# Weighting the expert rows in the common order of the engines

## What was changed

Each row of the experts gets a weight: 0.7 for peer_u and 1.3 for peer_v of the unit's first tile, 0.85 and 1.15 for the second, 1.0 for sample rows and the few steps at the end. The running sum of the weights, divided by its total, takes the place of the even spacing in the sort. It is used only in windows that have prompt mixers; the fourth window keeps the even spacing. The order of the rows among themselves, the order of the mixers' steps among themselves, and every instruction stay.

```diff
-            return steps, {"pool": pool, "sp": sp, "dve": dve, "act": act, "pe": pe}
+            weight = {("u", 0): 0.7, ("v", 0): 1.3, ("u", 1): 0.85, ("v", 1): 1.15}
+            weights = [weight[which, b.part] if which and not b.sample else 1.0 for which, b, _ in map(at_step, range(steps))]
+            progress = [float(p) for p in np.cumsum(weights)]
+            return steps, {"pool": pool, "sp": sp, "dve": dve, "act": act, "pe": pe}, [p / progress[-1] for p in progress]
...
-            steps, programs = experts(phases, not of_prompt) if phases else (0, {})
+            steps, programs, progress = experts(phases, not of_prompt) if phases else (0, {}, [])
...
-            times += [((n + 1) / steps, 2, "experts") for n in range(steps)]
+            times += [(progress[n] if of_prompt else (n + 1) / steps, 2, "experts") for n in range(steps)]
```

## The program it belongs to

```python
x = x + gt1 * (concat([o_a, o_b, o_c]) @ w_out)          # the mixers
h2 = rms_norm(x, norm2_g) * (1.0 + sc2) + sh2
...                                                       # idx, gate: 128 experts per token, by top-16 per head
act = gelu(einsum('nd,ned->ne', xk, u_tab[ik]))           # dot with 128 rows of peer_u
y = einsum('ne,ned->nd', gk * act, v_tab[ik])             # weighted sum of 128 rows of peer_v
x = x + gt2 * y
```

## Baseline

| | before |
|---|---|
| time, median of 3 runs | 4324.01 us (4320.08 to 4324.35) |
| the profiled execution | 4311.65 us, span 4309.9 us |
| PE / DVE / ACT / POOL busy | 60% / 58% / 15% / 53% of the span |
| gathers of peer_u, peer_v | 1056 and 1056, 1033 and 996 ns of GpSimd each |
| bytes moved by DMA | 1372.44 MB, mean 318 GB/s |

### One profiled run, no edit

How to read it: one execution, slowest core, us unless ns; L and a number is a source line. 1 busy time by engine, 2 the same in 40 slices (tenths; PEclk the granted TensorE clock), 3 DMA queues, 4 the chain that set the end, 5 groups by cost and what they waited for, 6 DMA issues and landing times. The chain is left out here.

```text
span 4309.9 us, 42888 instructions
## 1 busy us (share of the span) xinstructions
PE 2578.7 (60%) x12614; PEld 1454.0 (34%) x12614; DVE 2508.5 (58%) x5542; ACT 663.7 (15%) x1791; POOL 2290.8 (53%) x2244
## 2 busy tenths in 40 slices
PE   6963977757467656474764656676575233545374
PEld 2532564126233542162343315433551111111120
DVE  1218344668651885788278667933957786356502
ACT  1123111001133011111311111142111000000100
POOL 0017400027667656746775675666557655655465
PEclk8975988869669877696886867888787656677676
DMA  6525424649999998999999999999999999999998
GB/s 224 178 59 165 126 84 155 231 121 383 324 337 387 356 385 343 404 382 396 393 374 378 361 393 363 385 408 358 330 365 378 348 343 348 390 386 406 365 365 262
DMA packets 557825, 1372.44 MB, mean 318 GB/s; under 512 B 67034, under 2 KB 258787, under 8 KB 556396
## 3 DMA queue, kind: packets, MB, share of 16 engines
q0 software_dynamic: 306176, 1107.44, 67.2%
q1 hardware_dynamic: 232988, 245.48, 17.0%
q10 hardware_dynamic: 18432, 16.79, 1.1%
HBM read 1357.75 MB, written 11.95 MB: 318 GB/s over the span
## 5 line engine op out<-in xcount | busy, mean ns | idle before, releaser
L2528 POOL DMA_INDIRECT arena<-in_peer_u_dram,arena x1056 | 1090.9, 1033 | 1077.7 <-DVE arena L2584 441.8
L2528 POOL DMA_INDIRECT arena<-in_peer_v_dram,arena x1056 | 1052.0, 996 | 553.0 <-issue 272.3
L2584 DVE CUSTOM_DVE_ANT_0 arena<-arena,banks 128x1024 f32<-128x1024 f32 x801 | 936.1, 1215 | 58.7 <-DMA arena<-in_peer_u_dram,arena 41.4
L2694 PE MATMUL banks<-arena 128*32 128x512 f32 x4096 | 677.9, 793 | 430.7 <-DMA arena<-in_peer_v_dram,arena 425.6
L2694 PEld LDWEIGHTS banks<-arena 128*32 128x32 f32 x4096 | 146.0, 130 | 865.8 <-issue 861.4
L2584 DVE CUSTOM_DVE_ANT_0 arena<-arena 128x1024 f32<-128x1024 f32 (+1 forms) x255 | 302.3, 1223 | 181.3 <-DMA arena<-in_peer_u_dram,arena 175.6
L828 PE MATMUL banks<-arena 128*128 128x256 f32 (+1 forms) x1024 | 245.4, 401 | 26.6 <-PEq L818 26.6
L2204 POOL DMA_INDIRECT arena<-in_cache_sb_k_dram,arena x64 | 83.8, 1309 | 332.6 <-POOLq L2197 305.7
L828 PEld LDWEIGHTS banks<-arena 128*128 128x128 f32 x1024 | 203.0, 201 | 70.1 <-issue 40.1
L655 PE MATMUL banks<-arena 128*9 128x512 f32 x384 | 183.0, 634 | 33.5 <-PEq L653 19.6
L822 PE MATMUL banks<-arena 128*128 128x264 f32 (+1 forms) x768 | 173.6, 387 | 17.9 <-PEq L818 17.9
(11 more groups left out here) (361 smaller groups left out, 3806.7 us busy)
## 6 DMA issues: line engine op xcount, KB each, us to landing
arena<-in_w_in_dram SPq DMA_DIRECT2D x52, 1024.0 KB, 16.4
arena<-in_w_ada_dram SPq DMA_DIRECT2D x24, 2048.0 KB, 9.8
arena<-in_w_out_dram SPq DMA_DIRECT2D x24, 1024.0 KB, 14.6
arena<-in_peer_wq_dram SPq DMA_DIRECT2D x24, 1024.0 KB, 11.6
arena<-in_peer_u_dram,arena POOLq DMA_INDIRECT x1056, 7.9
arena<-in_peer_v_dram,arena POOLq DMA_INDIRECT x1056, 7.0
arena<-in_cache_sb_k_dram SPq DMA_DIRECT2D x128, 128.0 KB
arena<-in_cache_sb_v_dram SPq DMA_DIRECT2D x128, 128.0 KB
```

Source lines behind the costliest of these rows:

```text
L2528: pool_.indirect_dma_start(G_[g % GR][0:b.parts, :], None, tables[0 if which == "u" else 1], bass.IndirectOffsetOnAxis(ap=rows_of, axis=0) ...
L2584: vec.tensor_tensor_reduce(row, row, h, 1.0, 0.0, ALU.mult, ALU.add, b.AV[0:b.parts, n:n + 1]).then_inc(freed_by_dve, 1)
L2694: last = pe_.matmul(ps[6 + i][j * QUAD:(j + 1) * QUAD, :], DR[:, r % NDR, j, :], G_[b.of_row[4 * r + j] % GR][:, i * GBLK:(i + 1) * GBLK], ...
```

## Timing with the edit

Run time went up by 0.93%.

The kernel became slower: 4358.29 us, median of 5 runs (4350.77 to 4373.16), against 4320.08 us (4314.72 to 4324.35) in 5 runs of before; the ratio is 1.0093, 95% interval 1.0075 to 1.011. The profiled execution took 4354.22 us, with a span of 4352.4 us.

A forecast was written before the change was run, and what follows sets the result against it. GpSimd's gathers were taken to set the pace; 40 us gained beside peer_u less 10 us lost beside peer_v gave 30 us of gain, hence 4294 us, 8 times in 10 between 4235 and 4335 us.

The forecast's parts named there:

- GpSimd's gathers set the pace: In the four row stretches per unit, gathers on GpSimd pace the kernel: 1.23 us each beside peer_v, 1.43 us beside peer_u.
- the mixers' VectorE work beside peer_u is what doesn't fit: In 80 us of peer_u, 56 dot products fill 68 us of VectorE; the mixers' some 7 us no longer fit.
- 40 forecast: Gain in the peer_u stretches: half of the 80 us that a 23% cut of VectorE's 354 us wait would save.
- the mean cut of 23%: Mixers' steps taken from the peer_u stretches: 30% from the first, 15% from the second; 80 us saved if all theirs.
- the price of the steps added beside peer_v: In the peer_v stretches, the added 23% would cost 43 us by the same rule; a quarter, 10 us, was taken.
- VectorE's room: In the first peer_v stretch VectorE has room, busy only 12 of 80 us; given for counting a quarter of 43 us.
- The way to a slower kernel that the prediction named: Squeezed top-16 searches finish late in the last peer_v stretch, TensorE's stalls grow: 4357 us; chance of slower overall 0.19.
- TensorE's stalls growing by 43 us: Part of the slower case: GpSimd's waits for TensorE's rows grow by the full 43 us against the 40 us gained.
- 10 in each unit: Part of the slower case: the next unit's first rows wait for late searches, an assumed 10 us for each of three units.

## Looking back

### Why the prediction was wrong

The forecast was 30 us faster; the kernel became 38 us slower (4358.29 us, before 4320.08). The main cause: TensorE frees the rows of peer_v in the same in-order queue in which it does the mixers' steps, and mixers' steps moved beside these rows hold their buffers, so that GpSimd can't gather. In the six peer_v stretches of the three changed windows GpSimd's wait for TensorE's rows rose from 147 to 246 us, and they grew by 94 us; the six peer_u stretches shrank by 62 us, and the fourth window added 9. With TensorE taken out of the freeing of all but the first four of these rows in a stretch, the same order made the peer_v stretches 14 us shorter instead of 94 us longer.

- That GpSimd's gathers set the pace, and that the mixers' VectorE work beside peer_u is what doesn't fit, was right. 62 us were gained in the peer_u stretches, against 40 forecast. There GpSimd's wait for dot products fell from 292 to 231 us, 21%, about the mean cut of 23% that the prediction had worked out and then halved without a measurement.
- The step that failed is the price of the steps added beside peer_v: the prediction scaled TensorE's wait by the added 23%, to 43 us, and took a quarter of it, 10 us, because VectorE has room there. They cost 94 us. Two things were wrong in it. The cost was scaled from the waits that were there, as if each mixer's step cost the same wherever it stood; but with 23% more steps the wait for TensorE's rows grew by 68%. And VectorE's room was counted, when it is TensorE that frees these rows. TensorE was busy for 65 of 80 us and took the row products in between; the ring has 12 buffers, and TensorE multiplies the rows by fours. In the worst stretch (peer_v of the first tile in the third window, 31 us longer) the first four rows waited until 2814.90 us behind the end of the mixers' input projection, and GpSimd stood for 15.5 us; later TensorE stood 11.5 us at a transposition of a mixer and GpSimd for 10.1 us. Beside peer_u GpSimd hardly waits for TensorE's rows: under 5 us for the prompt's rows in the six stretches, in both kernels.
- The way to a slower kernel that the prediction named was that the top-16 searches at the end of the mixers are squeezed and the next unit's first rows wait, together with TensorE's stalls growing by 43 us. The time given for it, 4357 us, was met by luck: the loss came mostly from TensorE's stalls, and these cost 94 us rather than 43. The searches themselves came late by little: the last step of the last one began 10.7 us after the first gather of the fourth window instead of 4.1 us, and the 128 rows there took 4 us more, not 10 in each unit. With only the first tile's weights, which leave the end of the mixers at its old spacing, the kernel was still 1.0068 times as long as before. The squeezed end also adds to TensorE's waits: 29 of the 108 us by which its waits ahead of other work grew beside peer_v are at a transposition in the search.
- It is not only the matmuls' size. With the mixers' input and output projections cut to an eighth, the changed order was still 32 us slower than the even one (4229.78 us against 4198.18), and 77 us were lost beside peer_v. What the cut took out of TensorE's work came back as waits in its queue. How the loss divides between work and waits stays open.
- The clock doesn't explain it: in the worst stretch it was 0.86 in both traces, and in five of the six peer_v stretches the granted clock after was within 0.03 of before (in the sixth it was higher, 0.83 against 0.76).

The Trainium skill, "Trainium Architecture — The Big Picture", section "Inside one NeuronCore", says that each engine runs its own instruction stream and that the engines meet only through semaphores. The trace fits: GpSimd's next gather began at 2817.08 us, only after TensorE's row products that began at 2814.90 us. That TensorE takes its own instructions in order is what the trace shows beside it: these products began where the projection's block ended, though their four rows had been requested before 2789 us.

### What to carry to other kernels

When two streams of work share the engines in one order, price a moved step by the engine that frees the buffers beside it: here GpSimd waited for TensorE's rows under 5 us beside the rows that VectorE frees, and 147 us, with the added steps 246 us, beside the rows that TensorE frees. Don't take the ring's length for the pause that it covers: 12 buffers at 1.23 us per gather are some 15 us, but a wait of 11.5 us at TensorE still stopped GpSimd for 10.1 us. An estimate of why: of the 15 us a median of 7.0 pass between the issue of a gather of peer_v and its landing (in the kernel before), and four rows, some 5 us of gathers, are multiplied together. So look for single blocks and waits of more than a few us; the busy share of the engine doesn't show them. A wait that shrinks at one engine is only a gain if the engine that gets the work has no wait of its own that grows; here both were on the list of waits, and the smaller one was the more sensitive.

### What the runs showed of the hardware

When the row products were left out, TensorE had less to do and its granted clock fell, from a mean of 0.76 over the changed kernel to 0.69: in the second tile's peer_v stretch of window 2 it was 0.61 with 45 us busy of 178, against 0.78 with 117 us busy of 199 in the changed kernel. Some of what was left ran slower: 80 matmuls of the attention took 426 ns each instead of 312. With the projections cut short instead, one block of 48 instructions took 14.9 us at 0.50 (1.2 GHz), and 9.0 us at 0.88, between the two levels, in the changed kernel. So leaving work out of an engine can make the work that remains slower, and a run that leaves work out tells less by its total than by its stretches. The Trainium skill, "TensorE: Matmul & The Clock Gate", section "What's actually happening", describes the throttled clock as the default that activity releases; the rows here agree.
